# Small root products spread between large ones, gates as three rounded products, memory's squares added by VectorE, and a shared end: one change to an encoder block on eight cores

**Profiler page.** One profiled execution on the slowest core, in us unless ns is written; L12 is line 12 of the kernel. 1 busy time (PEld: TensorE's weight loads), 2 busy tenths in 40 slices (PEclk: granted clock), 3 DMA queues, 4 the chain that ended last, 5 costly groups with the idle time before them and its releaser, 6 DMA issues.

```text
span 1093.1 us, 12959 instructions; the slowest of 8 cores (1090.3 to 1093.1 us)
## 1 busy us (share of the span) xinstructions
PE 1070.1 (98%) x5092; PEld 879.6 (80%) x5092; DVE 748.3 (68%) x938; ACT 468.9 (43%) x617; POOL 55.1 (5%) x42
## 2 busy tenths in 40 slices
PE   7999899999999999999999999999999999999997
PEld 5788688888888888878888888787879979887886
DVE  5669967677686656546765663588764586878986
ACT  6312633333333333424544552114213365668774
POOL 0000000000000000000100212200100100032000
PEclk9999999999999999999999999999999999999999
DMA  7241356866776243488777763232311153999991
GB/s 250 78 102 43 117 163 178 263 204 183 231 217 195 74 140 107 135 229 269 190 196 195 192 183 99 77 110 94 96 49 40 40 193 116 299 342 336 343 344 66
DMA packets 60316, 185.21 MB, mean 169 GB/s; under 512 B 5216, under 2 KB 5728, under 8 KB 49888
## 3 DMA queue, kind: packets, MB, share of 16 engines
q1 hardware_dynamic: 59680, 183.34, 55.4%
q10 hardware_dynamic: 576, 1.05, 0.3%
HBM read 151.60 MB, written 32.24 MB: 168 GB/s over the span
## 4 chain that ended last, share of the span: by engine, by line
PE 88%; DVE 4%; DMA 3%; ACT 2%; issue 1%; POOL 1%; SPq 0%; POOLq 0%; DVEq 0%; ACTq 0%
PE PS L1153 10%; PE PS L1155 10%; PE PS L1154 10%; PE PS L1125 6%; PE PS L1126 5%; PE PS L1127 5%; PE PS L1374 5%; PE PS L1376 4%; PE PS L1375 4%; PE PS L1183 3%; PE PS L1185 3%; PE PS L1184 3%; PE PS L1068 2%; PE PS L1067 2%; PE PS L1069 2%; PE PS L1279 1%
## 5 line engine op out<-in xcount | busy, mean ns | idle before, releaser
L1154 PE MATMUL PS<-xl,op_h 128*128 128x512 f32 x504 | 196.0, 389 | 0.0
L1671 DVE TENSOR_TENSOR sl<-sr,sh 128x1024 fp32r<-128x1024 f32 x77 | 95.1, 1238 | 70.2 <-ACT sh L623 70.1
L623 ACT ACTIVATE sh<-sr 128x1024 fp32r<-128x1024 f32 x77 | 81.4, 1060 | 104.6 <-DMA sr<-hid_ops 104.4
L1125 PE MATMUL PS<-sh 128*128 128x512 f32 x308 | 119.9, 389 | 1.5 <-DVE sl L1671 1.5
L1126 PE MATMUL PS<-sl,sh 128*128 128x512 f32 x308 | 119.8, 389 | 0.0
L1127 PE MATMUL PS<-sh,sl 128*128 128x512 f32 x308 | 119.8, 389 | 0.0
L1153 PE MATMUL PS<-XH,op_h 128*128 128x512 f32 x288 | 113.3, 393 | 3.0 <-DVE u L1684 1.6
L1154 PEld LDWEIGHTS PS<-xl,op_h 128*128 128x128 f32 x504 | 94.6, 188 | 20.6
L1676 DVE TENSOR_TENSOR wgu_rest<-wgu_raw,op_h 128x512 fp32r<-128x512 f32 x72 | 49.7, 690 | 66.1 <-ACT op_h L641 66.1
L660 ACT ACTIVATE u<-u 128x512 f32<-128x512 f32 x36 | 22.7, 632 | 128.0 <-DVE u L1684 128.0
L656 ACT ACTIVATE u<-PS 128x512 f32<-128x512 f32 x54 | 32.2, 597 | 89.9 <-PE PS L1155 89.9
(11 more groups left out here) (479 smaller groups left out, 2407.9 us busy)
## 6 DMA issues: line engine op xcount, KB each, us to landing
wgu_raw<-in_wgu SPq DMA_DIRECT2D x21, 1024.0 KB, 6.1
sr<-hid_ops SPq DMA_DIRECT2D x77, 256.0 KB, 4.5
hid_ops<-hs SPq DMA_DIRECT2D x10, 1792.0 KB, 9.2
raw_G<-in_w_tail SPq DMA_DIRECT2D x12, 1024.0 KB, 15.5
down_x<-in_wd SPq DMA_DIRECT2D x22, 512.0 KB, 10.2
wd_sums<-down_x SPq DMA_DIRECT2D x11, 1024.0 KB, 9.9
sr<-wd_sums SPq DMA_DIRECT2D x44, 256.0 KB, 3.3
raw_A<-in_w_tail SPq DMA_DIRECT2D x9, 1024.0 KB, 15.5
```

The source lines that it names most:

```text
L623: nc.scalar.activation(step_high[n % 7][:], step_raw[n % 7][:], ACT.Copy).then_inc(gu_hi, 1)
L1125: mm(o, h[:, 0, w], h[:, 1], start=t == 0 and not on, stop=False, skip_group_check=on)
L1154: mm(o, h[:, k], x_ops_l[j][:, k], start=False, stop=False, skip_group_check=on)
L1671: tt(step_rest[n % 7][:], step_raw[n % 7][:], step_high[n % 7][:].bitcast(F32), ALU.subtract).then_inc(gu_lo, 1)
```

**Starting point.**

| what | value |
|---|---|
| time, median of 3 | 1094.64 us |
| the profiled execution's own time | 1095.4 us |
| span of its slowest core (cores: 1090.3 to 1093.1) | 1093.1 us |
| busy share of TensorE, weight loads, VectorE, ScalarE, GpSimd | 98%, 80%, 68%, 43%, 5% |
| share of TensorE in the chain that ended last | 88% |
| idle of TensorE before L1088, the first unit's products, waiting for ScalarE | 8.1 us |
| all other waits of TensorE together | 8.8 us |
| unit 2 (the third): first product, first product of unit 3 | 33.80 us, 51.37 us |
| gates' passes (L1203, second group) start, next group starts | 805.15 us, 812.01 us |
| the last two scalings of the result (L2290), 128x512 each | 0.88 us together, from 1089.28 us |

**Reference program.**

```python
h = rms_norm(x, ffn1_norm_g)
x = x + 0.5 * (silu(h @ w_gate) * (h @ w_up)) @ w_down        # D_FF = 2816
h = rms_norm(x, mix_norm_g)
proj = h @ w_in                                               # z, x/B/C, dt | q, k, v
y_ssd = ssd_mixer(proj[..., :IN_SSD], ...)                    # ends in y * silu(z), grouped norm
y_diff = diff_attention(proj[..., IN_SSD:], ...)
x = x + concat([y_ssd, y_diff]) @ w_out
h = rms_norm(x, xattn_norm_g)
m = rms_norm(mem, mem_norm_g)                                 # mem: 256 tokens
x = x + cross_attention(h, m, w_q, w_kv, w_o)
h = rms_norm(x, ffn2_norm_g)
x = x + 0.5 * (silu(h @ w_gate2) * (h @ w_up2)) @ w_down2
return rms_norm(x, final_norm_g)

def rms_norm(x, g):
    return x * rsqrt(mean(x * x, -1) + 1e-5) * g
```

**Change tried.**

- The eight one-column products and the eight spreading products of the first norm are issued one at a time behind the large products 18 to 25 and 36 to 43 of the third unit, instead of eight together before its second and fifth k.
- The gates z are no longer a float32 product of the normed own tokens with w_own: w_own is split into a high and a low part (8192 columns of work for ScalarE and VectorE together), and three f32r products per k with XH and XL are made; ScalarE's Silu applies the root as its scale.
- ScalarE squares the memory one chunk earlier; VectorE adds the eight tiles to one in three additions, and TensorE sums one tile over the partitions instead of eight.
- VectorE takes the last share of the recurrence before the first score maximum, and adds it later.
- In the second feed-forward step ScalarE splits piece 1 of gate/up before it rounds the first half of hT, not after; GpSimd makes that piece's low part.
- At the end the mean is formed by one operation behind the second sum instead of two, ScalarE scales and sends the second half of the result, and VectorE and SyncE the first.

```diff
@@ buffers
+    small_end = top
+    (mem_sq,), _ = run(small_end, ("mem_sq", [P, KT, M], F32))
+    (own_l,), _ = run(G0, ("own_l", [P, KT * HALF], F32R))
+    (own_h,), end = run(small_end, ("own_h", [P, KT * HALF], F32R))
@@ scalar
             split_weights(10)
+            act.wait_ge(s_own, 48)
+            for part in range(2):
+                w = slice(part * PIECE, (part + 1) * PIECE)
+                nc.scalar.activation(own_h[:, w], own_w[:, w], ACT.Copy).then_inc(wdt_hi, 1)
             split_weights(11)
             act.wait_ge(z_proj, 1)
-            nc.scalar.activation(zn[:], PS[:, 5], ACT.Silu).then_inc(z_done, 1)
+            nc.scalar.activation(zn[:], PS[:, 5], ACT.Silu, scale=rn[:, 2, 0:1]).then_inc(z_done, 1)
...
-                    if q == 6:
+                    if q == 5:
                         act.wait_ge(mem_scaled, 1)
+                        act.wait_ge(v_proj, TC)
                         nc.scalar.activation(mem_h[:], memX[:], ACT.Copy).then_inc(mem_hi, 1)
...
+                if q == 3:
+                    act.wait_ge(s_mem, 16)
+                    nc.scalar.activation(mem_sq[:], memX[:], ACT.Square).then_inc(msq_done, 1)
                 if q == 4:
-                    act.wait_ge(s_mem, 16)
-                    act.wait_ge(v_proj, TC)
-                    nc.scalar.activation(mem_sq[:], memX[:], ACT.Square).then_inc(msq_done, 1)
-                if q == 5:
                     act.wait_ge(rs_inv, 3)
...
             split("gu", 2)
+            split("gu", 1)
             h_high(2)
-            split("gu", 1)
             split("gu", 3)
...
+            act.wait_ge(res_done, 1)
+            act.wait_ge(nroot_done, 5)
+            nc.scalar.activation(res[:, HALF:D], res[:, HALF:D], ACT.Copy, scale=rt[:, 2, 2:3]).then_inc(nroot_done, 1)
+            act.wait_ge(nroot_done, 6)
+            act.dma_start(out[:, HALF:D], res[:, HALF:D]).then_inc(s_out, 16)
@@ tensor
+            def between(u, n):
+
+                if u == 2 and 18 <= n < 26:
+                    if n == 18:
+                        pe.wait_ge(s_cst, 32)
+                        pe.wait_ge(sq_added, KT - 1)
+                    t = n - 18
+                    row = mm(PS[:, 6, t:t + 1], ssum[:, t * P:(t + 1) * P], cst[:, INV1024:INV1024 + 1], start=True, stop=True)
+                    if n == 25:
+                        row.then_inc(rs_done, 1)
+                if u == 2 and 36 <= n < 44:
+                    if n == 36:
+                        pe.wait_ge(rn_done, 1)
+                    t = n - 36
+                    spread = mm(PS[:, 6 + t // 4, t % 4 * P:(t % 4 + 1) * P], rn[:, 2, t:t + 1].to_broadcast([P, P]), ident, start=True, stop=True)
+                    if n == 43:
+                        spread.then_inc(rb_done, 1)
@@ gate_up
-                    if u == 2 and k == 1:
-                        root_rows(0)
-                    if u == 2 and k == 4:
-                        root_spread(0)
                     for w in range(2):
                         o = PS[:, unit_bank(u) + w]
                         mm(o, wgu_h[:, k, w], XH[:, k, tok], start=k == 0, stop=False)
+                        between(u, 6 * k + 3 * w)
                         mm(o, wgu_h[:, k, w], XL[:, k, tok], start=False, stop=False)
+                        between(u, 6 * k + 3 * w + 1)
                         last = mm(o, wgu_l[:, k, w], XH[:, k, tok], start=False, stop=k == KT - 1)
+                        between(u, 6 * k + 3 * w + 2)
@@ gates
+            def own_gates():
+                for k in range(KT):
+                    if k % 4 == 0:
+                        pe.wait_ge(wdt_lo, 2 + k // 4)
+                    w = slice(k * HALF, (k + 1) * HALF)
+                    mm(PS[:, 5], XH[:, k, 0:P], own_h[:, w], start=k == 0, stop=False)
+                    mm(PS[:, 5], XL[:, k, 0:P], own_h[:, w], start=False, stop=False)
+                    last = mm(PS[:, 5], XH[:, k, 0:P], own_l[:, w], start=False, stop=k == KT - 1)
+                last.then_inc(z_proj, 1)
...
-            own_proj(3, 5, z_proj)
+            own_gates()
@@ value units
-                if q == 5:
-
-                    pe.wait_ge(msq_done, 1)
-                    for k in range(KT):
-                        last = mm(PS[:, 1, 0:M], ones, mem_sq[:, k], start=k == 0, stop=k == KT - 1)
-                    last.then_inc(msum_done, 1)
+                if q == 4:
+
+
+                    pe.wait_ge(sq_added, KT - 1 + 16 + 1)
+                    mm(PS[:, 1, 0:M], ones, mem_sq[:, 0], start=True, stop=True).then_inc(msum_done, 1)
@@ vector
             split_weights(10)
+            for part in range(2):
+                w = slice(part * PIECE, (part + 1) * PIECE)
+                dve.wait_ge(wdt_hi, 2 + part)
+                tt(own_l[:, w], own_w[:, w], own_h[:, w].bitcast(F32), ALU.subtract).then_inc(wdt_lo, 1)
             turn_k(1)
             out_k(3)
             split_weights(11)
...
+                if q == 3:
+                    dve.wait_ge(msq_done, 1)
+                    own.done(tt(mem_sq[:, 0:4], mem_sq[:, 0:4], mem_sq[:, 4:8], ALU.add))
+                    own.done(tt(mem_sq[:, 0:2], mem_sq[:, 0:2], mem_sq[:, 2:4], ALU.add))
+                    tt(mem_sq[:, 0], mem_sq[:, 0], mem_sq[:, 1], ALU.add).then_inc(sq_added, 1)
+                    own.mark(tt(memX[:], memX[:], par[:, G_MEM:G_MEM + KT].unsqueeze(2).to_broadcast([P, KT, M]), ALU.mult))
...
             low_part("mk", 0)
+            own.done(take_share(TC - 1))
             largest(0)
-            add_share(TC - 1)
...
             dve.wait_ge(y_read, 1)
+            own.done(tt(y_o[:], y_o[:], y_t[:], ALU.add))
             own.done(tt(y_n[:], y_n[:], y_o[:], ALU.add))
...
-            own.done(tt(rt[:, 1, 3:4], rt[:, 0, 2:3], rt[:, 0, 3:4], ALU.add))
-            mean_root(rt[:, 1, 3:4], rt[:, 1, 2:3], rt[:, 1, 2:3], D, ninv_done)
+            own.done(stt(out=rt[:, 1, 2:3], in0=rt[:, 0, 3:4], scalar=1.0 / D, in1=rt[:, 1, 3:4], op0=ALU.mult, op1=ALU.add))
+            nc.vector.reciprocal(rt[:, 1, 2:3], rt[:, 1, 2:3]).then_inc(ninv_done, 1)
             dve.wait_ge(nroot_done, 5)
-            for n in range(2):
-                ts(res[:, cols(n)], res[:, cols(n)], rt[:, 2, 2:3], None, ALU.mult).then_inc(res_done, 1)
+            ts(res[:, cols(0)], res[:, cols(0)], rt[:, 2, 2:3], None, ALU.mult).then_inc(res_done, 1)
```

More of the change, by code:

```diff
@@ L194, in build @@
     (w_side, e_side), _ = run(C0 + 6 * TC * 16 * 4, ("w_side", [P, TC, NH], F32), ("e_side", [P, TC, NH], F32))
-    (ef, lam, lam_t, a_stat, a_nm, a_sum, a_inv, o_stat, y_stat, rt, m_max, m_sum), top = run(
-        top, ("ef", [P, 16], F32), ("lam", [P, 8], F32), ("lam_t", [P, 2, HD], F32), ("a_stat", [P, 8], F32), ("a_nm", [P, 8], F32), ("a_sum", [P, 8], F32),
+    (lam_t,), _ = run(C0 + 4 * TC * 16 * 4, ("lam_t", [P, 2, HD], F32))
+    (ef, lam, a_stat, a_nm, a_sum, a_inv, o_stat, y_stat, rt, m_max, m_sum), top = run(
+        top, ("ef", [P, 16], F32), ("lam", [P, 8], F32), ("a_stat", [P, 8], F32), ("a_nm", [P, 8], F32), ("a_sum", [P, 8], F32),
         ("a_inv", [P, 2, 8], F32), ("o_stat", [P, 4, 4], F32), ("y_stat", [P, 4, 2], F32), ("rt", [P, 3, 4], F32), ("m_max", [P, 2, 4], F32),
@@ L218, in build @@
     (mem_l,), _ = run(W0, ("mem_l", [P, KT, M], F32R))
-    (mem_sq, mem_h), _ = run(W0 + 16384, ("mem_sq", [P, KT, M], F32), ("mem_h", [P, KT, M], F32R))
+    (mem_h,), _ = run(W0 + 24576, ("mem_h", [P, KT, M], F32R))
+    (mem_sq,), _ = run(small_end, ("mem_sq", [P, KT, M], F32))
     (r_mem,), _ = run(CR0 + 18432, ("r_mem", [P, 2, M], F32))
@@ L241, in build @@
     (own_w,), _ = run(G0, ("own_w", [P, KT * HALF], F32))
+    (own_l,), _ = run(G0, ("own_l", [P, KT * HALF], F32R))
+    (own_h,), end = run(small_end, ("own_h", [P, KT * HALF], F32R))
+    assert end <= G0
     slot_at = {"A": W0 + 16384, "B": W0, "C": XL0, "D": XL0 + 16384, "E": XH0, "F": XH0 + 16384, "G": G0}
@@ L541, in _ @@
                     sp.dma_start(gfin[:], gfin_d).then_inc(s_gfin, 16)
-            for n in range(2):
-                sp.wait_ge(res_done, n + 1)
-                sp.dma_start(out[:, n * HALF:(n + 1) * HALF], res[:, n * HALF:(n + 1) * HALF]).then_inc(s_out, 16)
+            sp.wait_ge(res_done, 2)
+            sp.dma_start(out[:, 0:HALF], res[:, 0:HALF]).then_inc(s_out, 16)
             sp.wait_ge(s_out, 32)
@@ L1036, in root_rows @@
             def root_rows(n):
-                if n == 0:
-                    pe.wait_ge(s_cst, 32)
                 pe.wait_ge(sq_added, KT - 1 + 16 * n)
@@ L1197, in proj, with own_queries @@
                 last.then_inc(blk_done, 1)
-            def own_proj(n, bank, signal):
-                pe.wait_ge(s_own, 16 * n)
+            def own_queries():
+                pe.wait_ge(s_own, 32)
                 for k in range(KT):
-                    last = mm(PS[:, bank], hown[:, k, 2:2 + P], own_w[:, k * HALF:(k + 1) * HALF], start=k == 0, stop=k == KT - 1)
-                last.then_inc(signal, 1)
```

(33 more changed lines are left out.)

**Outcome.** New time over old: 0.9961, so close to no change.

The changed kernel takes 0.9961 of the time before, interval 0.9946 to 0.9976. On the 1094.64 us of before that is about 1090.4 us, 4.3 us less; the profiled execution took 1090.47 us. The forecast was 1087.7 us.

What follows compares the result with a forecast made beforehand. TensorE, busy for 98% of the span, was taken to bound the kernel. Gains of 0.6 + 1.3 + 3.1 + 0.6 + 0.9 + 0.4 = 6.9 us gave 1087.7 us, range 1085.2 to 1091.5.

Steps and rivals of the forecast that it cites:

- Gates: Gate stage: sixteen passes of 7.0 us become twenty-four products of 5.6 us, splits fitting into idle time; gain 1.3 us.
- Memory's squares: Squares of the memory: sixteen TensorE passes, 3.6 us, become two, 0.45 us, VectorE's additions delaying nobody; gain 3.1 us.
- Third unit: Spreading the sixteen one-column passes between large products removes 1.1 + 1.6 us, but most is given back; 0.6 us taken.
- the new wait: Before the fourth unit TensorE waits about 1.8 us for VectorE's copy and two multiplications, which may itself halve the clock.
- The full clock: Large products after the spread passes keep full speed, where nine took 3.7 us instead of 2.1; 1.6 us gone.
- the old wait for the sum of squares: TensorE's 1.1 us before the sixteen one-column passes disappears, since spread passes come after the sum is ready.
- First scores: The 1.0 us wait for the first combined scores loses up to 0.7 us of VectorE's moved addition; gain 0.6 us.
- The wait for GpSimd: Second feed-forward step: the 1.0 us wait for GpSimd's low part goes with the earlier split, 0.1 returns; gain 0.9 us.
- The end: Final scaling: half of the 0.88 us moves from VectorE to ScalarE; gain 0.4 us.
- The prediction's way to end slower: Halved clock, VectorE's lateness stalling the seven-product stage, an earlier memory transfer delaying value eviction: 10 us, 1098 us; slower 0.03.

**Why the prediction was right in its direction and too large in its size.**

The main cause of the gain: TensorE, busy for 98% of the span, has less to do for two side computations. Sixteen passes on the memory's squares became two, and the stretch of the value units got 2.4 us shorter. The float32 product for the gates, also sixteen passes, became 24 f32r products, and its stretch got 1.28 us shorter. That is 3.7 of the 4.0 us by which the median core's span fell. A kernel with these two parts alone showed the same 3.7 us (77.4 us from the tenth projection block to the last value unit instead of 81.0). With only the memory's part taken out of the changed kernel 2.5 us came back. The other four parts nearly cancel: the third unit and what follows up to the down stage -0.6 (not clear of the spread between cores), the scores -0.43, the second feed-forward step and the end -0.23, the moved split +0.89.

The prediction summed 6.9 us of gain and came to 1087.7 us; measured are about 4.3 us and 1090.4 us. The misses all point one way: GpSimd 1.8 us, the memory 0.7, the end 0.25, the scores 0.2, and 6.9 less these is the 4.0 us of the median core. That 1090.4 still lies in the stated range, 1085.2 to 1091.5, is owed to the width of the range; the largest miss, a gain that came as a loss, was not foreseen. Point by point:

- **Gates, right.** Forecast: sixteen passes of 7.0 us become 24 products of 5.6 us, gain 1.3. Measured 1.28, the same on every core. (From 7.0 to 5.6 would be 1.4; counted from start to the next group's start the passes took 6.86.) Both splits ended before TensorE wanted them.
- **Memory's squares, right in kind, too large.** Forecast 3.1 us, measured 2.4. The passes did shrink nearly as forecast, by 3.0 us. What was not read is ScalarE's order. The root of the memory's mean stood ahead of a value eviction and waited 1.42 us for VectorE's reciprocal of 1.75 us. A later unit needs the bank that this eviction clears, and its start came 0.5 us late (0.32 us of it shown as a wait). With the root moved behind that eviction, and the memory's rounding one chunk later, the stretch fell from 57.09 to 56.55 us.
- **Third unit, right in its sum, partly for another reason.** Forecast 0.6 us: a start of the fourth unit 1.1 us earlier, of which only 0.6 was taken because the new wait might halve the clock, a discount that was not worked out. Measured 0.7 less 0.1 behind it on the median core, but cores of one kernel differ by up to 3 us here, so the match is in part luck. Over the profiles the fourth unit starts at 51.4 to 51.5 us with the old order (two kernels) and, with the new one and the late spread, at 50.4 to 50.8 (five kernels). The new wait before the fourth unit was forecast as 1.8 us and is 1.71 on all cores; with the spreading products issued 1.86 us earlier it vanished. The full clock came too, on all eight cores. But the old wait for the sum of squares did not simply go: on six of eight cores 0.5 to 1.3 us came back at once as a wait for the low parts of the weights, which VectorE makes after the sums. And the cost of the old order varied more than the one core that was read could show: that core took 17.6 us for the unit, others of the same profile 17.1 to 20.3.
- **First scores, right, with a small return.** Forecast 0.6 us for taking VectorE's addition out of the way of the first combined scores; 0.62 came, and 0.19 went back over the four heads. With the addition put back in its old place that return was 0.04.
- **The wait for GpSimd, wrong; this is the step that failed.** The prediction held that moving ScalarE's split ahead of its rounding of hT takes away a wait of 1.0 us for 0.1 us: gain 0.9. The wait did go, but the stretch got 0.89 us longer, an error of 1.8 us. The forecast's 0.1 us allowed for ScalarE's step alone; it had no term for what GpSimd does to VectorE beside it. Started earlier, GpSimd's subtractions, 6.4 us of them, lie on VectorE's most urgent operations. While it ran, the low part of hT took 1.37 us instead of 0.69, a low part of weights 3.37 instead of 2.28, and GpSimd itself took 7.5 us; TensorE then waited 0.88 us for the first, and 0.80 us for the residual behind the second. With the old order of the split alone put back the stretch returned to 15.95 us; with the new order, but GpSimd's work cut to a tenth of its time (most of one low part left out), it took 15.23 us. So GpSimd running beside VectorE cost 1.6 us, and without it the step would have gained 0.7.
- **The end, right in kind, too large.** Forecast 0.4 us, for giving half of the last scaling to ScalarE; measured 0.15, about what cores of one kernel differ by: ScalarE needs 0.72 us for a half that takes VectorE 0.49, so that the longer of two parallel halves is hardly shorter than the 0.88 us for both on VectorE.

The prediction's way to end slower did not come. It feared that the new wait would halve the clock and that VectorE's lateness would stall TensorE again in the seven-product stage, for 10 us. The clock stayed full, and from the fourth unit to the down stage TensorE took 0.11 us more.

The trace of before gave a sign of the failed step: the second low part of hT, with GpSimd running, already took 1.18 us there, and the first, without it, 0.69 (timeline of the kernel before, slowest core):

```profile
989.71 0.69 DVE L2184 TENSOR_TENSOR hT_l<-hT,hT_h 128x512 fp32r<-128x512 f32 x1 [0.70 <-ACT hT_h L901]
...
991.57 6.38 POOL L1029 TENSOR_TENSOR low_F<-raw_F,high_Z 128x512 fp32r<-128x512 f32 x4 [7.27 <-ACT high_Z L817]
...
995.64 1.18 DVE L2184 TENSOR_TENSOR hT_l<-hT,hT_h 128x512 fp32r<-128x512 f32 x1 [0.70 <-ACT hT_h L901]
```

The Trainium skill, "GPSIMD Engine Reference", section "Specifications", says that GpSimd shares its interfaces to SBUF with VectorE and that they contend when VectorE runs with two inputs from SBUF. The traces agree: the two stretched operations are subtractions of two tensors in SBUF, 1.37 us against 0.69 and 3.37 against 2.28.

Not tested by a run, but read from the trace: where the score stage gives back its 0.19 us. All of it falls before one product of the third head. That product waits in the program until ScalarE has copied the memory's keys (kmT) out of PSUM. In the kernel before that copy ended 0.64 us before the product started; in the changed kernel, where TensorE arrives earlier, it ended 0.14 us before. Timelines, core 2, first of the kernel before, then of the changed one:

```profile
903.57 0.60 ACT L836 ACTIVATE kmT<-PS 128x512 f32<-128x512 f32 x1
...
904.81 0.36 PE L1374 MATMUL PS<-mem_h,high_C 128*128 128x256 f32 x1
```

```profile
898.58 0.59 ACT L847 ACTIVATE kmT<-PS 128x512 f32<-128x512 f32 x1
...
899.31 0.36 PE L1415 MATMUL PS<-mem_h,high_C 128*128 128x256 f32 x1
```

Still open: of what the down stage gains or loses nothing can be said, since cores of one kernel differ by up to 2 us there.

**What to carry to other kernels.**

Where one engine is busy for nearly all of the span, count what a change takes out of its order first; most of those terms arrived here (3.7 of 4.3 us), while of a removed wait a part came back at the next thing that the late engine makes. Before an operation is moved forward in an engine's order, look at what stands behind it (the value eviction) and at what it sets off on a third engine: here an earlier start of GpSimd was paid for by VectorE's operations of that moment (1.37 us instead of 0.69), so it belongs beside operations that nobody waits for. And read a stretch on all cores before it is priced: the wait for the sum of squares was 0.6 us on one core and 2.2 on another.

**What the runs showed of the hardware.**

- **The clock after a wait and short passes.** In the kernel before, all eight cores ran at 1.2 GHz for 3.4 us (one of them 6.8) after waiting 0.57 to 2.2 us for the sum of squares and running sixteen one-column passes in a row. With the same passes in the two-part kernel, three cores that waited 0 to 0.44 us kept 2.4 GHz (1.84 us for the passes against 3.31 on a core that had waited 2.14 us). One core that was granted 0.81 of the clock fell to 0.50 there without a wait. With the passes spread between large products, waits of up to 1.3 us that ended 1.7 us before the first of them, and of 1.71 us behind them, left the clock at 2.4 GHz on every core. No run put a wait right in front of spread passes, so which of the two, spacing or distance from the wait, keeps the clock is open.
- **A small product cost the same at either place.** Two float32 passes of one or of 128 columns took 0.22 us more between two products of 512 columns, and 0.22 us in a row. Spreading them buys time for who waits, not time of TensorE.
- **GpSimd and VectorE slow each other.** VectorE's subtraction of 512 columns went from 0.69 to 1.37 us, GpSimd's four from 6.4 to 7.5 us. One by one these four took 1.30, 1.74, 3.31 and 1.29 us in the changed kernel, and the two long ones began while a subtraction of VectorE's was under way. VectorE's two stretched ones in turn began while one of GpSimd's was. That looks as if each waited for the other's running operation to end; no run tests it.
- **ScalarE scales slower than VectorE.** The same 128x512 scaling took 0.72 us on ScalarE and 0.49 on VectorE.
